# First modulation by quarters of its columns, with three open products, and weight loads planned a block ahead

**Profile.** How to read it: one execution, slowest core, us unless ns; L and a number is a source line. 1 busy time by engine, 2 the same in 40 slices (tenths; PEclk the granted TensorE clock), 3 DMA queues, 4 the chain that set the end, 5 groups by cost and what they waited for, 6 DMA issues and landing times.

```text
span 3302.1 us, 32895 instructions
## 1 busy us (share of the span) xinstructions
PE 2851.8 (86%) x12732; PEld 2291.7 (69%) x12732; DVE 2253.7 (68%) x3087; ACT 1355.4 (41%) x1676; POOL 47.2 (1%) x57
## 2 busy tenths in 40 slices
PE   0678959868699999999878997778998999999998
PEld 0567848647577777777656875556776888888887
DVE  7657557556687898997776667777675555555555
ACT  1424232333454444444545443444434444434443
POOL 0100000000000000000001000000000000000000
PEclk9989979989799999999989998898999999999999
DMA  9784354468577676776647885554775445555553
GB/s 378 272 296 173 122 192 142 143 237 311 195 261 280 234 252 246 250 264 241 248 179 244 306 292 184 181 190 173 285 293 186 171 186 183 187 187 183 186 196 141
DMA packets 166252, 732.21 MB, mean 222 GB/s; under 512 B 17208, under 2 KB 48640, under 8 KB 104784
## 3 DMA queue, kind: packets, MB, share of 16 engines
q1 hardware_dynamic: 78064, 516.77, 42.0%
q10 hardware_dynamic: 87072, 212.11, 18.8%
q0 software_dynamic: 960, 1.23, 0.2%
HBM read 708.57 MB, written 21.47 MB: 221 GB/s over the span
## 4 chain that ended last, share of the span: by engine, by line
PE 66%; DVE 16%; DMA 7%; ACT 5%; ACTq 3%; issue 2%; SPq 0%; POOL 0%; DVEq 0%
PE psum L1654 20%; PE psum L1655 19%; PE psum L1656 19%; DVE w_lo L2273 3%; PE psum L1646 3%; DVE mod_raw L2297 2%; DMA raw<-w_ada 2%; ACT w_hi L1975 2%; ACTq L2040 1%; DMA mod_raw<-w_ada 1%; DVE ff_y L2273 1%; DVE raw L2297 1%; PE psum L1745 1%; DVE da_qk L2273 1%; DVE x_res L2273 1%
## 5 line engine op out<-in xcount | busy, mean ns | idle before, releaser
L2273 DVE TENSOR_TENSOR w_lo<-raw,w_hi 128x1024 fp32r<-128x1024 f32 (+1 forms) x880 | 1069.6, 1223 | 713.8 <-ACT w_hi L1975 709.5
L1975 ACT ACTIVATE w_hi<-raw 128x1024 fp32r<-128x1024 f32 (+1 forms) x880 | 922.3, 1056 | 1037.3 <-PE psum L1656 872.7
L1654 PE MATMUL psum<-w_hi,act_a_hi 128*128 128x512 f32 (+1 forms) x2016 | 825.7, 410 | 58.9 <-DVE w_lo L2273 44.7
L1655 PE MATMUL psum<-w_lo,act_a_hi 128*128 128x512 f32 (+1 forms) x2016 | 805.6, 400 | 0.0
L1656 PE MATMUL psum<-w_hi,act_a_lo 128*128 128x512 f32 (+1 forms) x2016 | 805.3, 399 | 0.0
L1654 PEld LDWEIGHTS psum<-w_hi,act_a_hi 128*128 128x128 f32 x2016 | 387.3, 192 | 154.6 <-DVE w_lo L2273 53.2
L1656 PEld LDWEIGHTS psum<-w_hi,act_a_lo 128*128 128x128 f32 x2016 | 386.5, 192 | 90.7
L1655 PEld LDWEIGHTS psum<-w_lo,act_a_hi 128*128 128x128 f32 x2016 | 387.8, 192 | 83.3
L1654 PE MATMUL psum<-w_hi,act_b_hi 128*128 128x512 f32 x640 | 264.5, 413 | 2.3 <-DVE w_lo L2273 2.3
L1655 PE MATMUL psum<-w_lo,act_b_hi 128*128 128x512 f32 x640 | 257.2, 402 | 0.0
L1656 PE MATMUL psum<-w_hi,act_b_lo 128*128 128x512 f32 x640 | 257.1, 402 | 0.0
(11 more groups left out here) (399 smaller groups left out, 2694.5 us busy)
## 6 DMA issues: line engine op xcount, KB each, us to landing
raw<-w_ff SPq DMA_DIRECT2D x128, 1024.0 KB, 4.8
mod_raw<-w_mod ACTq DMA_DIRECT2D x192, 512.0 KB, 5.5
raw<-w_ffn_up SPq DMA_DIRECT2D x88, 1024.0 KB, 6.6
raw<-w_in SPq DMA_DIRECT2D x80, 1024.0 KB, 6.0
mod_raw<-w_ada ACTq DMA_DIRECT2D x128, 512.0 KB, 5.3
raw<-w_ffn_down SPq DMA_DIRECT2D x44, 1024.0 KB, 6.8
raw<-w_ada SPq DMA_DIRECT2D x32, 1024.0 KB, 5.6
raw<-w_in_moba SPq DMA_DIRECT2D x24, 1024.0 KB, 6.0
```

The lines of the kernel that those rows point to most:

```text
L1654: e.matmul(out, act.hi[:, k0 + k, rows], hi[:, k, :], start=first and k == 0, stop=False)
L1655: e.matmul(out, act.hi[:, k0 + k, rows], lo[:, k, :], start=False, stop=False)
L1975: e.activation(hi, src, ACT.Copy).then_inc(s.w_hi, 1)
L2273: return e.tensor_tensor(out, a, b, op)
```

**Old kernel.**

| | us |
|---|---|
| median of 3 runs | 3323.83 (3321.65 to 3333.55) |
| the profiled execution | 3304.39 |
| its span in the profile | 3302.1 |
| TensorE busy | 2851.8 (86%) |
| VectorE busy | 2253.7 (68%) |
| ScalarE busy | 1355.4 (41%) |
| DMA | 732.21 MB, mean 222 GB/s |

**Task.**

```
mod = (c_act @ w_ada + b_ada)[:, None, :]          # w_ada: 2048 x 12288, float32
sh1, sc1, g1, sh2, sc2, g2 = jnp.split(mod, 6, axis=-1)
h = rms_norm(x, norm_mix) * (1.0 + sc1) + sh1
x = x + g1 * hybrid_mixer(h, w_in, w_out, ...)     # proj = h @ w_in: codes, r, k, v, moba, retention
h = rms_norm(x, norm_ffn) * (1.0 + sc2) + sh2      # needs sh2, sc2
x = x + g2 * conv_glu_ffn(h, ...)
```

**Patch.**

- The 32 tiles of the first modulation are taken in four quarters, each with four columns' tiles of `sh1` and four of `sc1`. They go through four slots of their own (the two halves of `x_res`, the staging buffer, two modulation slots), and no longer through the weights' raw slots.
- Each quarter norms, transposes and scales its two pairs of k tiles as soon as it is there.
- Three products (codes, r, k) are open at once, in three pairs of PSUM banks, and go on by a quarter of their k tiles at a time; the fourth (v) follows as before. The weights come in that order. Two spare banks are fewer until the third product is copied out.
- The later modulations begin when all four quarters are normed.
- The RWKV codes' stream begins when the first of the three products ends.
- The remainder of the norm is always made by VectorE in this first norm (every second one was by GpSimd).
- Everywhere in the kernel, a weight block's load stands in the plan as soon as a raw slot's former block is planned, up to three blocks, and not when its first part is split.

```diff
+    def load_ahead(self):
+        while self.blocks and self.loads - self.whole < RAW_SLOTS:
+            src, width = self.blocks.popleft()
+            self.loaded.append([*self.load(src, BLOCK_KT * width), width, 0])
+
     def _make(self):
         if self.block is None:
-            if not self.blocks:
+            self.load_ahead()
+            if not self.loaded:
                 return
-            src, width = self.blocks.popleft()
-            self.block = [*self.load(src, BLOCK_KT * width), width, 0]
+            self.block = self.loaded.popleft()
...
         if half + 1 == BLOCK_KT // PART_KT:
             self.block = None
+            self.whole += 1
+            self.load_ahead()
...
-    spare = Banks([psum[:, b, :] for b in range(4, 8)], never)
+    spare = Banks([psum[:, b, :] for b in range(6, 8)], never)
...
     def modulations():
+        while "mix_normed" not in tok:
+            yield
         for _ in range(MOD_SLOTS - 1):
             load_mod_rows()
...
-    W.add(ins["w_in_codes"], [0], k_full, RW_CODES)
-    W.add(ins["w_in_rkv"], range(3), k_full)
+    for k in k_full:
+        W.add(ins["w_in_codes"], [0], [k], RW_CODES)
+        W.add(ins["w_in_rkv"], range(2), [k])
+    W.add(ins["w_in_rkv"], [2], k_full)
...
-    first_modulation()
...
+    def first_quarters():
+        slots = [x_res[:, 0, :], x_res[:, 1, :], park.staging[:, :, :, :].rearrange("p b t n -> p (b t n)"),
+                 m.mod_raw[:, 0:2, :].rearrange("p b n -> p (b n)")]
+        quarter = KT // 4
+        tiles = [(part, qd * quarter + n) for qd in range(4) for part in range(2) for n in range(quarter)]
...
+        for i, (part, k) in enumerate(tiles):
+            qd, n = k // quarter, i % len(slots)
+            if i % (2 * quarter) == 0:
...
+                    step("norm_rows", out=places[pair], src=places[pair], rms=m.rms[:, 0, :], free=never, ready=[r])
...
+                    step("norm_turn", rows=scaled, src=places[pair], bank=bank, free=bank_free, base_in=base_in)
...
+            step("ada_row", slot=slots[n], row=c_rows[:, :, :].rearrange("p h n -> p (h n)"),
...
+            load(n)
+            if i == quarter:
+                W.ahead()
+            if (i + 1) % (2 * quarter):
+                yield
...
+            step("mod_scale", dst=mod_cols[:, 1, ks], norm=col["norm_mix"][:, ks], last=free[n], plus=1.0)
...
+                step("norm_features", bank=bank, turned=turned, mod=tok["mix"], free=never, feat=places[pair],
...
+            tok[f"quarter{qd}"] = done
+            yield
...
+        tok["mix_normed"] = [done]
+        yield
...
+    quarters = stream(first_quarters(), 1)
+    need("quarter0")
     mods = stream(modulations(), 3)
-    normed_activation(rows, 0, "mix", act_a, None, [r])
...
-    rw_parked = [park.product(act_a, rw_rows, 3 * RW_WIDTH, RW_CODES)]
-    stream(rwkv_codes(rw_parked[0]), 2, 1)
-    rw_parked += [park.product(act_a, rw_rows, j * NW) for j in range(3)]
+    def opened(act, plans):
+        held = [pairs.take(), pairs.take(), (psum[:, 4:6, :], never, 2)]
+        n_parts = KT // PART_KT
+        for quarter in range(4):
+            need(f"quarter{quarter}")
+            for (banks, free, turn), (width, dst, c0) in zip(held, plans):
+                for part in range(quarter * n_parts // 4, (quarter + 1) * n_parts // 4):
+                    hi, lo, landed, at = W.take()
+                    for t in range(TT):
+                        step("products", t=t, out=banks[:, t, 0:width], act=act, k0=part * PART_KT, hi=hi, lo=lo,
...
+                        advance()
...
+    opened(act_a, [(RW_CODES, rw_rows, 3 * RW_WIDTH), (NW, rw_rows, 0), (NW, rw_rows, NW)])
+    rw_parked.append(park.product(act_a, rw_rows, 2 * NW))
     need("codes")
```

More of the change, by code:

```diff
@@ L131, in __init__ @@
         self.part_used = sem("part_used")
-        self.pair_free = [sem("pair_free0"), sem("pair_free1")]
+        self.pair_free = [sem(f"pair_free{n}") for n in range(3)]
         self.ada_row, self.mod_used = sem("ada_row_added"), sem("mod_row_added")
+        self.ada_in = [sem(f"ada_in{n}") for n in range(4)]
         self.mod_col = sem("mod_columns")
@@ L224, in release, with add @@
         self.free[n] = point
+    def add(self, banks, point):
+        self.banks += banks
+        self.free += [point for _ in banks]
 class Act:
@@ L253, in __init__ @@
         self.free = [self.never for _ in range(SPLIT_SLOTS)]
+        self.loaded, self.whole = deque(), 0
         self.block = None
@@ L302, in taken, with ahead @@
         self.used += 1
-        while self.made < self.used + SPLIT_SLOTS - 1 and (self.blocks or self.block):
+        self.ahead()
+    def ahead(self):
+        while self.made < self.used + SPLIT_SLOTS - 1 and (self.blocks or self.loaded or self.block):
             self._make()
@@ L404, in emptied @@
     def emptied(turn):
+        if turn == 2:
+            read = tick(s.pair_free[2])
+            spare.add([psum[:, 4, :], psum[:, 5, :]], read)
+            return read
         pairs.release(turn, tick(s.pair_free[turn]))
@@ L620, in __init__, with to @@
             self.n = 0
-        def product(self, act, dst, c0, width=NW, func=ACT.Copy):
+        def to(self, dst, c0, width=NW, func=ACT.Copy):
             b = self.n % 2
@@ L633, in epilogue, with product @@
                 stored.append(self.free[b][0])
+            return epilogue, stored
+        def product(self, act, dst, c0, width=NW, func=ACT.Copy):
+            epilogue, stored = self.to(dst, c0, width, func)
             product(act, KT, width, epilogue)
@@ L650, in plan_block, with load @@
     r = inverse_rms(0, summed)
+    def first_quarters():
[3 more added lines that the diff above has]
+        tiles = [(part, qd * quarter + n) for qd in range(4) for part in range(2) for n in range(quarter)]
+        source, landed, free = iter(tiles), deque(), [never for _ in slots]
+        def load(n):
+            tile = next(source, None)
+            if tile is not None:
+                step("ada_load", n=n, slot=slots[n], src=w_ada[tile[0] * KT + tile[1]], free=free[n])
+                landed.append(tick(s.ada_in[n], 16))
+        for n in range(len(slots)):
+            load(n)
+        places = [rows[:, :, p * PART_KT * P:(p + 1) * PART_KT * P] for p in range(KT // PART_KT)]
+        for i, (part, k) in enumerate(tiles):
+            qd, n = k // quarter, i % len(slots)
+            if i % (2 * quarter) == 0:
+                turns = []
+                for pair in (2 * qd, 2 * qd + 1):
+                    step("norm_rows", out=places[pair], src=places[pair], rms=m.rms[:, 0, :], free=never, ready=[r])
+                    scaled = tick(s.norm_rows)
+                    bank, bank_free, turn = spare.take()
+                    turned = tick(s.norm_tr)
+                    step("norm_turn", rows=scaled, src=places[pair], bank=bank, free=bank_free, base_in=base_in)
+                    turns.append((pair, bank, turn, turned))
+            b = part * KT + k
+            free[n] = tick(s.ada_row)
+            step("ada_row", slot=slots[n], row=c_rows[:, :, :].rearrange("p h n -> p (h n)"),
+                 bias=mod_b["ada"][:, b:b + 1], dst=mod_cols[:, part, k:k + 1], landed=landed.popleft(),
+                 silu_in=silu_of["rows"], cols_in=cols_in)
+            load(n)
+            if i == quarter:
+                W.ahead()
+            if (i + 1) % (2 * quarter):
+                yield
+                if i % (2 * quarter) in (2, 5):
+                    yield
+                continue
+            ks = slice(qd * quarter, (qd + 1) * quarter)
+            step("mod_scale", dst=mod_cols[:, 1, ks], norm=col["norm_mix"][:, ks], last=free[n], plus=1.0)
+            tok["mix"] = tick(s.mod_col)
+            for pair, bank, turn, turned in turns:
+                ks = slice(PART_KT * pair, PART_KT * (pair + 1))
+                made, rounded, done = tick(s.norm_feat), tick(s.norm_hi), tick(s.norm_lo_v)
+                step("norm_features", bank=bank, turned=turned, mod=tok["mix"], free=never, feat=places[pair],
+                     scale=mod_cols[:, 1, ks], shift=mod_cols[:, 0, ks], made=made, hi=act_a.hi[:, ks, :],
+                     lo=act_a.lo[:, ks, :], act_free=never, rounded=rounded, on_pool=False)
+                spare.release(turn, made)
+                act_a.ready[pair] = done
+            tok[f"quarter{qd}"] = done
+            yield
+        park.free = [[free[2]], [free[2]]]
+        for n in range(MOD_SLOTS):
+            mod_free[n] = free[3]
+        rw_start.extend([done, tok["mix"]])
+        tok["mix_normed"] = [done]
+        yield
@@ L651, in plan_block @@
+    rw_start = []
+    quarters = stream(first_quarters(), 1)
+    need("quarter0")
     mods = stream(modulations(), 3)
-    normed_activation(rows, 0, "mix", act_a, None, [r])
-    rw_start = [*tok["mix_normed"], tok["mix"]]
     mask_names = ["rw_incl", "rw_strict", "rw_level1_t"] + [f"rw_level{1 << n}" for n in range(6)]
```

(27 more changed lines are left out.)

**Predicted.** The prediction took DMA to set the old first 215 us, and VectorE (about 118 us) against DMA (about 110 us) the new stretch. Terms -40 + 18 + 5 - 8 gave -25 to -30 us: 3297 us, range 3268 to 3319.

**After the run.** Run time went down by 0.78%.

The changed kernel took 3299.59 us (median of 4 runs, 3297.77 to 3303.74), the kernel before 3324.7 us in the same comparison: ratio 0.9922, 95% interval 0.9901 to 0.9943. The kernel before scatters from run to run: over the three comparisons of this study it took 3302.48 to 3333.55 us in 35 runs, with a median of 3316.1 us. Against that the gain is 16 us, against the first comparison 25 us. The two profiled executions differ by less, 3304.39 us before and 3303.74 us after; so the traces are good for where time moved, stage by stage, and the sum is read from the timed runs.

The account below looks back on a forecast made before the run.

Parts of the forecast that it names:

- What bounds the new stretch: First modulation with three products inside: VectorE about 118 us of row products, splits and norms; DMA about 110 us plus inputs.
- The saving of 40 us: First stage: last quarter ready near 128 us, fourth product done at 167 to 180 us instead of 214.5, some 40 us saved.
- The rows given back: Ahead of the feed-forward norm: ten more later modulation rows fall due, costing 13 to 26 us, say 18.
- The codes at 5 us: RWKV code chain, squeezed into one and a half products: costs perhaps 5 us.
- The loads ahead at 8 us: Stage borders: weight loads ordered a block earlier in SyncE's queue may gain 8 us.
- The slower case named in the prediction: Splits queue behind VectorE row products, TensorE clock low; four products end near 200 us, total about 3345 us; slower: chance 0.07.

**Why the prediction was right in its total and wrong on the way to it.**

**The main cause.** The kernel became faster because three of the first four products now run while the first modulation is made: the fourth product's result is copied out at 195.6 us, where it was 215.5 us in one trace of the kernel before and 218.8 us in another. That is 20 to 23 us. It is not the open products by themselves (three products held open at once, fed by quarters): with them, and the weight loads planned as before, the kernel took 3364.3 us, 1.4% slower than before, because VectorE stood 65 us in nine waits for splits whose weight block had been ordered too late. Nor is it the loads planned ahead by themselves: the kernel before with these alone came to a ratio of 0.9979 (0.9957 to 1.0001). So most of the gain comes only from the two together.

**What bounds the new stretch: right.** The prediction put VectorE at 118 us and DMA at 110 us and more, so VectorE as the limit. From the second quarter on VectorE is busy with short gaps only (17 to 20 us in each 20 from 80 to 140 us) at 2.35 us a tile and 1.22 us a split, as forecast. TensorE comes in bursts; from 80 to 120 us it is busy 17 of 40 us and its granted clock is 0.66 and 0.76, a mean over its two levels, 1.2 and 2.4 GHz. The last quarter's three products took 23 us from the norm's last remainder (148.8 us) to the third copy out (171.9 us), in the forecast of 16 to 25 us.

**The saving of 40 us: wrong, and this is the step that failed.** The prediction had the last quarter ready near 128 us and the fourth product done at 167 to 180 us. They came at 148.8 us and 195.6 us, so half of the saving was there. A last quarter at 128 us leaves VectorE 10 us ahead of its 118 us of work and no wait within it. In the trace it begins its first tile at 25.3 us, works 102 us and waits 21.5 us, which gives 148.8 us. So the costs of the instructions were right and the work ahead of the last quarter was even 16 us less (18 of the 24 splits had been made by then); what the sum put at nothing are the late start and the waits. Two things stand ahead in VectorE's order: the inverse root mean square, so that the first tile starts at 25.3 us (14.5 us in the kernel before), and, after five tiles, the split of the first weight block, 10.4 us of waiting. The other 10.5 us are eight short waits for ScalarE in the norms of the four quarters. What is lost in the first quarter shows at the end of the stage. With the norm moved behind the fourth tile the first tile started at 16.8 us, the first quarter was normed 7.6 us earlier and the fourth product was out 7.2 us earlier, at 188.4 us. With the weight loads moved forward as well, these were 11.6 us and 11.5 us: the fourth product was out at 184.1 us. The rest of the saving, down to the 167 to 180 us of the forecast, was not reached by these two moves: DMA then runs at a share of 1.01 from 20 to 40 us and VectorE waits 5.4 us for a tile.

The Trainium skill, TensorE: Matmul & The Clock Gate, section "Architectural detail: the array is 16× 32×32, not 1× 128×128", says of the queues of ScalarE and VectorE that they are strict FIFO, first in, first out. This trace agrees: the sixth modulation tile had been ordered near 30 us and such loads took 5 to 7 us to land, but it ran at 50.8 us, behind the split for which VectorE stood 10.4 us and whose block was ordered only at 37.1 us.

**The rows given back: right in kind, near in size.** The rows of the later modulations start later than before, so that some fall due all at once ahead of the feed-forward norm, with TensorE standing still. The forecast was 10 more of these forced rows and 18 us (13 to 26). When the fourth product was out, 10 rows were missing indeed (9 made, where there had been 19); 8 more were forced, 14 for 6, and TensorE's stand grew by 13.9 us, from 21.4 to 35.3 us. The prediction read the old six as back to back at 2.6 us each; VectorE takes 1.2 us for one and waited 8.0 us for their loads, and the fourteen came at 2.1 us each. The prediction also gave the missing rows no value in the stretch where they had been. A run speaks against that: with the later modulations' rows at every second tick instead of every third the stand fell to 5.7 us, but the stretch ahead of it grew by 41 us for 45.6 us of added VectorE work (36 rows, of which 14 had been forced), and the kernel took 3302.3 us. So a forced row, 2.1 us with TensorE idle, is dearer than one among the mixers (1.2 us of VectorE, nine tenths of it on the path), but that one isn't free either. Whether moving only the fourteen would pay was not measured.

**The codes at 5 us: not seen.** The prediction gave 5 us to the chain of the RWKV codes, squeezed into one and a half products. The stretch from the fourth product to the first residual product is 7.0 us shorter after the change, not longer: 540.4 us, and 541.5 and 541.7 us in the two kernels with moved norm and loads, where three traces with the first modulation ahead of the products have 545.7 to 550.8 us. Fewer rows of the later modulations are not the reason, for it has 57 where there were 54, and VectorE is busy 5.7 us longer in it. The cause stays open.

**The loads ahead at 8 us: the small term is not shown, its role was missed.** The prediction priced weight loads ordered a block earlier as a gain at stage borders, to be added. The kernel before with these loads alone came to a ratio of 0.9979, not clear of zero. In the traces the second block takes 1574 to 1577 us with them and 1581 to 1584 us without, but the feed-forward stage 871 to 885 us with them and 864 to 870 us without: there SyncE stands at a load whose slot isn't free while the vector rows that ScalarE needs come behind it (its waits for them: 6.0 us before, 26.0 us after). How much of the longer feed-forward stage these waits make is not shown. What the loads ahead do is to let the open stage work at all: without them the kernel took 65 us more.

**Why the total still fit.** The forecast was 3297 us, and 3299.6 us was measured. The first stage gave 20 us less than forecast (20 for 40); the rows cost 4 us less, and the stretch behind the fourth product was 12 us better than forecast with its codes. From the start to the feed-forward norm that makes 12 us between the first two traces, where the forecast had 17 without the loads ahead (40 less 18 less 5). Behind the norm the trace of the changed kernel loses these 12 us again (21 us in the feed-forward stage, less 9.5 us in the second block). The timed runs show a gain of 16 to 25 us all the same. So that the total was met is in part luck: terms that cancel, and scatter of the kernel before that the traces don't explain. The slower case named in the prediction, splits queued behind row products up to 3345 us, found the right engine and queue, but the wait goes the other way: without the loads ahead the row products stood behind splits whose weights hadn't landed, and the kernel took 3364.3 us.

What stays open: the timed gain is 16 to 25 us while the traced executions differ by 0.7 us. Both traced executions of the kernel before were among its shortest, and no trace shows one of the longer runs.

**What to carry to other kernels.**

When a producer's stage is opened to let a consumer run inside it, write down each in-order queue across the first unit of work, not only the sums: what stands first on each engine there, and what that waits for, sets the start of a chain that has no slack later. A load must stand in its queue's order ahead of any wait that depends on the load's own consumer; here the same change of order was worth 0.2% alone, not clear of zero, and 65 us with the open products. Work that is put off comes due at the next hard dependence; to spread it over busy stages instead is not free where its engine has little idle time on the path (here 41 us of time for 45.6 us of added work).

**What had not been expected.**

- Planning loads earlier in a shared issue queue has a price: with loads ahead alone, ScalarE's waits for three later vector loads in the feed-forward stage went from 6.0 to 23.3 us, and that stage from 864 to 879 us.
- The kernel before, the same program on the same chip, ran from 3302 to 3328 us in 23 runs of one session, while the changed kernel's four lay within 6 us of each other. No cause was shown, and four runs are few: two close variants of the changed kernel spread over 11 us in eight runs and 15 us in six.
